# RWKV scan: where the value transposes, the masks and the reciprocals stand in a turn

## What was changed

The values of turn i+1 are transposed in the tail of turn i, right before that lane's `result`, into PSUM columns 384 to 511 of both banks of the lane's first pair, and ScalarE copies them to `vv` behind `uu`; the head no longer has that step. VectorE takes all masks of a lane (`tm`, `bt`, `mt`, `at`) and then `td` and `ti` before it goes to the other lane; ScalarE takes `kt` with `lt` and `qt`; where both lanes' scores are made in the head, TensorE makes both of a lane's scores before the other lane's. The reciprocals are made in four pieces of half the width, one behind each of the four levels.

```diff
@@ steps of the engines
+        def turned_values(g):
+
+            return psw[g][0][:, :, 2 * RW + 2 * C:2 * RW + 4 * C].rearrange("p b (m x) -> p b m x", x=C)
@@ ScalarE
+            def values_in(n, g):
+                turned_s[g].wait(act, n, "v")
+                values_s[g].mark(act.activation(quad(vv[g]), turned_values(g), ACT.Copy))
...
                     act_s[g].mark(act.activation(quad(qt[g]), turned_bank(g, 0), ACT.Copy, scale=-0.5))
-                for g in at_work(i):
                     pe_s[g].wait(act, i, "K")
                     dve_s[g].wait(act, i, "at" if lanes[g][i].out else "mt")
                     act_s[g].mark(act.activation(quad(kt[g]), turned_bank(g, 1), ACT.Copy))
-                for g in at_work(i):
-                    pe_s[g].wait(act, i, "V")
-                    act_s[g].mark(act.activation(vv[g][:], bank(g, 0, 1), ACT.Copy))
...
                         act_s[g].mark(act.activation(uu[g][:], bank(g, 0, 0), ACT.Copy))
                     for g in group:
+                        if g in at_work(i + 1):
+                            values_in(i + 1, g)
@@ TensorE
+            def values_turned(i, g):
+
+                copy_s[g].wait(pe, i, "vs")
+                pe.sem_inc(turn, 1)
+                turned_s[g].mark(each_turned(lambda pairs: psw[g][0][:, pairs, 2 * RW + 2 * C:2 * RW + 4 * C], vs[g]))
...
             def of_values(i, g):
-                act_s[g].wait(pe, i, "v")
+                act_s[g].wait(pe, i, "qt")
                 dve_s[g].wait(pe, i, "mt")
...
                 act_s[g].wait(pe, i, "u")
                 pe.sem_inc(turn, 1)
+                if g in at_work(i + 1):
+                    values_turned(i + 1, g)
                 if u.out:
                     pe_s[g].mark(each_term(g, 1, uu[g], bt[g], True, False, True))
...
                         with_rates(i, g)
-                for g in both:
-                    if not (g == 0 and goes_ahead(i - 1)):
                         turned_keys(i, g)
                         scores(i, g, 1, ks)
-                for g in both:
-                    dve_s[g].wait(pe, i, "bt" if lanes[g][i].out else "td")
-                    act_s[g].wait(pe, i, "qt")
-                    copy_s[g].wait(pe, i, "vs")
-                    pe.sem_inc(turn, 1)
-                    pe_s[g].mark(each_turned(lambda pairs: bank(g, 0, 1)[...], vs[g]))
...
                     act_s[g].wait(pe, i, "kt")
-                    dve_s[g].wait(pe, i, "at" if lanes[g][i].out else "mt")
+                    dve_s[g].wait(pe, i, "ti")
@@ VectorE
-            def inverse(n, g):
+            def inverse(n, g, half):
+                pairs = slice(half * PAIRS // 2, (half + 1) * PAIRS // 2)
                 prep_s[g].wait_last(v, n)
-                gi_s[g].mark(v.reciprocal(ginv[g][:], lanes[g][n].cur))
+                gi_s[g].mark(v.reciprocal(ginv[g][:, pairs], lanes[g][n].cur[:, pairs]))
...
                     dve_s[g].mark(v.tensor_tensor(quad(tm[g]), wide(g, 0, KEY), mask(u.z, M_NEG1_ST, four), ALU.mult))
+                    if u.out:
+                        dve_s[g].mark(v.tensor_tensor(quad(bt[g]), wide(g, 0, RHO), mask(u.z, M_NEG_INCL, four), ALU.mult))
+                    pe_s[g].wait(v, i, "K")
+                    dve_s[g].mark(v.tensor_tensor(quad(mt[g]), wide(g, 1, KEY), mask(u.z, M_STRICT, four), ALU.mult))
+                    if u.out:
+                        dve_s[g].mark(v.tensor_tensor(quad(at[g]), wide(g, 1, RHO), mask(u.z, M_INCL, four), ALU.mult))
                     dve_s[g].wait(v, i, "tt_m")
                     dve_s[g].mark(v.tensor_tensor(td[g][:], tm[g][:], b.unit[:].unsqueeze(1).to_broadcast(small), ALU.add))
...
-                for g in both:
-                    u = lanes[g][i]
-                    pe_s[g].wait(v, i, "K")
-                    dve_s[g].mark(v.tensor_tensor(quad(mt[g]), wide(g, 1, KEY), mask(u.z, M_STRICT, four), ALU.mult))
...
-                for g in at_work(i + 1):
-                    inverse(i + 1, g)
-                for s in LEVELS[:-1]:
+                for n, s in enumerate(LEVELS[:-1]):
...
+                    if n // 2 in at_work(i + 1):
+                        inverse(i + 1, n // 2, n % 2)
```

More of the change, by code:

```diff
@@ L1038, in steps @@
             return [Turns(sem(f"rws_{name}{g}"), [names(u) for u in lanes[g]]) for g in range(2)]
-        pe_s = steps("pe", lambda u: ["Q", "K", "V", "M", f"X{LEVELS[0]}", f"Y{LEVELS[0]}"]
+        pe_s = steps("pe", lambda u: ["Q", "K", "M", f"X{LEVELS[0]}", f"Y{LEVELS[0]}"]
                      + [x + str(s) for s in LEVELS[1:] for x in ("X", "Y")]
                      + (["A", "R", "U"] if u in lanes[1] else ["R", "A", "U"]) + (["B", "O"] if u.out else ["S"]))
-        dve_s = steps("dve", lambda u: ["tt_m", "td", "ti"] + ["bt"] * u.out + ["mt"] + ["at"] * u.out
+        dve_s = steps("dve", lambda u: ["tt_m"] + ["bt"] * u.out + ["mt"] + ["at"] * u.out + ["td", "ti"]
                       + [f"ti{s}" for s in LEVELS[:-1]] + [f"td{LEVELS[-2]}", "td_half", "td_end"]
                       + ["share"] * bool(u.boundary) + ["s1", "s2"] * (not u.out) + ["share"] * (u.boundary == 0) + ["run", "fwd"] * (u.boundary is not None))
-        act_s = steps("act", lambda u: ["lt", "qt", "kt", "v"] + [f"x{LEVELS[-1]}"] + ["r", "u"] + ["out"] * u.out)
+        act_s = steps("act", lambda u: ["lt", "qt", "kt"] + [f"x{LEVELS[-1]}"] + ["r", "u"] + ["out"] * u.out)
         prep_s = steps("prep", lambda u: ["p"] + ["rho"] * u.out + ["kf", "q", "k"])
@@ L1052, in phase_rwkv_scan @@
             [sem(f"rws_{name}{g}") for g in range(2)] for name in ("mask_in", "turned_in", "inverse_in", "product_in"))
-        gi_s = steps("gi", lambda u: ["gi"])
+        turned_s = steps("turned", lambda u: ["v"])
+        values_s = steps("values", lambda u: ["v"])
+        gi_s = steps("gi", lambda u: ["gi0", "gi1"])
         copy_s = steps("copy", lambda u: ["vs", "pd"] + ["ro"] * u.out)
@@ L1117, in prepare @@
                 g_.sem_inc(turn_g, 1)
-                gi_s[g].wait(g_, n, "gi")
+                gi_s[g].wait(g_, n, "gi1")
                 g_.sem_inc(turn_g, 1)
@@ L1161, in _ @@
                 copy_s[g].start(act)
+                values_s[g].start(act)
                 values(0, g)
+                values_in(0, g)
                 keys(0, g)
@@ L1196, in _ @@
                     for g in group:
+                        if g in at_work(i + 1):
+                            values_in(i + 1, g)
+                    for g in group:
                         if lanes[g][i].out:
@@ L1207, in _ @@
                 pe_s[g].start(pe)
+                turned_s[g].start(pe)
             def heads():
@@ L1257, in with_rates @@
                 act_s[g].wait_last(pe, i)
+                values_s[g].wait(pe, i, "v")
                 pe.sem_inc(turn, 1)
@@ L1351, in _ @@
             pe.wait_ge(state_in, 3)
+            for g in at_work(0):
+                values_turned(0, g)
             for i in range(n_turns):
@@ L1356, in _ @@
                         with_rates(i, g)
-                for g in both:
-                    if not (g == 0 and goes_ahead(i - 1)):
                         turned_keys(i, g)
                         scores(i, g, 1, ks)
-                for g in both:
-                    dve_s[g].wait(pe, i, "bt" if lanes[g][i].out else "td")
-                    act_s[g].wait(pe, i, "qt")
-                    copy_s[g].wait(pe, i, "vs")
-                    pe.sem_inc(turn, 1)
-                    pe_s[g].mark(each_turned(lambda pairs: bank(g, 0, 1)[:, 2 * pairs:2 * pairs + 2, :].rearrange("p m x -> p (m x)"), vs[g]))
                 for g in both:
@@ L1431, in _ @@
                 gi_s[g].start(v)
-                inverse(0, g)
+                for half in range(2):
+                    inverse(0, g, half)
             for st in (run[1], back, fwd):
@@ L1447, in _ @@
                     dve_s[g].mark(v.transpose(ti[g][:].rearrange("p m x -> p (m x)"), td[g][:].rearrange("p m x -> p (m x)")))
-                    if u.out:
-                        dve_s[g].mark(v.tensor_tensor(quad(bt[g]), wide(g, 0, RHO), mask(u.z, M_NEG_INCL, four), ALU.mult))
-                for g in both:
-                    u = lanes[g][i]
-                    pe_s[g].wait(v, i, "K")
-                    dve_s[g].mark(v.tensor_tensor(quad(mt[g]), wide(g, 1, KEY), mask(u.z, M_STRICT, four), ALU.mult))
-                    if u.out:
-                        dve_s[g].mark(v.tensor_tensor(quad(at[g]), wide(g, 1, RHO), mask(u.z, M_INCL, four), ALU.mult))
-                for g in at_work(i + 1):
-                    inverse(i + 1, g)
-                for s in LEVELS[:-1]:
+                for n, s in enumerate(LEVELS[:-1]):
                     for g in both:
```

## What the kernel has to compute

```python
rw = centred_conv3(rw.reshape(B, rows, GRID_W, -1), lp["rwkv_conv"], 2).reshape(B, T, -1)
y_a, rwkv_s = rwkv_branch(rw, rwkv_s0, lp, need_out)    # bidirectional RWKV-7 scan
...
merged = jax.nn.sigmoid(gate_a) * (y_a @ lp["w_branch_a"]) + jax.nn.sigmoid(gate_b) * (y_b @ lp["w_branch_b"])
x = x + gt1 * out_x
x = x + gt2 * peer_ffn(modulate(rmsnorm(x, norm2_g[i]), sh2, sc2), peer_wq[i], peer_keys[i], peer_u[i], peer_v[i])
```

## The kernel as it stood

| | |
|---|---|
| time, median of 3 | 962.33 us |
| the profiled execution: its time, its span | 958.34 us, 956.5 us |
| PE, PEld, DVE, ACT, POOL busy in the span | 72%, 43%, 54%, 27%, 37% |
| scan turns: first and last level product | 401.1 us, 637.6 us |
| granted TensorE clock, 480 to 510 us | 0.94 |
| granted TensorE clock, 510 to 540 us | 0.77 |
| DVE busy, 510 to 540 us | 18.56 of 30 us |
| DMA share, 510 to 540 us and 650 to 700 us | 0.01 and 0.79 |

### Profiler output for the unedited kernel

The page is one execution under the profiler, slowest core; times in us unless marked ns, Lnnn a source line. Parts: engine busy times, 40 slices in busy tenths (PEclk is TensorE's granted clock), DMA queues, the critical chain, the costliest instruction groups (busy, mean ns, idle before and its releaser), DMA issues. The chain is left out here.

```text
span 956.5 us, 16809 instructions; the slowest of 8 cores (945.8 to 956.5 us)
## 1 busy us (share of the span) xinstructions
PE 690.7 (72%) x6710; PEld 407.7 (43%) x6710; DVE 515.9 (54%) x1060; ACT 259.2 (27%) x598; POOL 356.5 (37%) x365
## 2 busy tenths in 40 slices
PE   5869886495999968588878877867760655657665
PEld 3248675254345424477667666753330211111111
DVE  1396668623743669666665656515339634333333
ACT  0544232112302577233332322213310210011001
POOL 0123545110020009444554434312006787777620
PEclk9879998888899998688998777858885799998998
DMA  8962665614410540500000000009808899999991
GB/s 243 331 183 87 199 199 175 199 40 153 154 61 1 177 132 26 176 2 3 2 1 3 1 2 2 2 1 311 284 13 243 268 318 319 331 332 326 326 326 32
DMA packets 38302, 143.07 MB, mean 150 GB/s; under 512 B 6424, under 2 KB 7960, under 8 KB 35296
## 3 DMA queue, kind: packets, MB, share of 16 engines
q1 hardware_dynamic: 19808, 75.11, 24.8%
q0 software_dynamic: 18432, 67.12, 21.7%
HBM read 141.95 MB, written 0.26 MB: 149 GB/s over the span
## 5 line engine op out<-in xcount | busy, mean ns | idle before, releaser
L2733 PE MATMUL ps_y<-v_rows,weighted_token_of 128*64 128x512 f32 x256 | 131.9, 650 | 103.3 <-DMA v_rows<-in_v,slot_expert 51.3
L2688 DVE SCALAR_TENSOR_TENSOR u_rows<-u_rows,h_rows 128x1024 f32<-128x1024 f32 x64 | 77.9, 1226 | 108.4 <-DMA u_rows<-in_u,slot_expert 83.2
L2733 PEld LDWEIGHTS ps_y<-v_rows,weighted_token_of 128*64 128x64 f32 x256 | 32.9, 145 | 201.8 <-issue 158.2
L1136 POOL TENSOR_TENSOR lm<-lt,rwkv_masks 128x256 f32<-128x256 f32 x85 | 61.1, 726 | 125.6 <-PE ps_rs L1221 80.0
L2679 POOL DMA_INDIRECT u_rows<-in_u,slot_expert x64 | 70.6, 1103 | 94.5 <-DVE slot_expert L2621 68.2
L2679 POOL DMA_INDIRECT v_rows<-in_v,slot_expert x64 | 77.2, 1207 | 32.6 <-PE ps_y L2733 18.1
L632 DVE SCALAR_TENSOR_TENSOR vM<-vM,silu_x 128x1024 f32<-128x1024 f32 x32 | 55.2, 1741 | 30.6 <-DMA vM<-in_ada_rows 30.5
L300 POOL TENSOR_TENSOR win_lo<-win_ring,win_hi 128x1024 fp32r<-128x1024 f32 x9 | 23.6, 2624 | 101.2 <-ACT win_hi L343 101.2
L1181 ACT ACTIVATE xd<-ps_rs 128x256 f32<-128x256 f32 x85 | 32.6, 383 | 103.6 <-PE ps_rs L1221 87.4
L1462 DVE TENSOR_TENSOR ti<-ti,ps_rs 128x256 f32<-128x256 f32 x68 | 27.5, 405 | 54.7 <-PE ps_rs L1221 54.7
L1221 PE MATMUL ps_rs<-ti,lm 64*64 64x64 f32 x1088 | 50.6, 244 | 7.4 <-DVEq L1466 5.4
(11 more groups left out here) (478 smaller groups left out, 1443.6 us busy)
## 6 DMA issues: line engine op xcount, KB each, us to landing
vM<-in_ada_rows SPq DMA_DIRECT2D x32, 512.0 KB, 4.6
wide<-in_w_wide SPq DMA_DIRECT2D x8, 2048.0 KB, 14.3
gate_w<-in_w_wide SPq DMA_DIRECT2D x10, 1024.0 KB, 6.3
win_ring<-in_w_rw SPq DMA_DIRECT2D x14, 512.0 KB, 6.2
fX<-in_ada_w SPq DMA_DIRECT2D x2, 2048.0 KB
x_slots<-in_x_slots SPq DMA_DIRECT2D x1, 2048.0 KB, 16.8
h_f<-in_ada_w SPq DMA_DIRECT2D x1, 2048.0 KB
ada_row<-in_ada_rows SPq DMA_DIRECT2D x4, 512.0 KB
```

The source lines that it names most:

```text
L1136: off = g_.tensor_tensor(lm[g][:], lt[g][:], mask(1 - lanes[g][i].z, M_OFF + n, [P, PAIRS, C]), ALU.mult)
L2688: v.scalar_tensor_tensor(out=u[:, s % RU], in0=u[:, s % RU], scalar=1.0, in1=b.h2_rows[:], op0=ALU.mult, op1=ALU.mult, accum_out=dots[:, s ...
L2733: mm = pe.matmul(ps_y[k][0:TO, :], lhs[:, s // GROUP % 2, s % GROUP], vv[:, s % RV, k * (D // 2):(k + 1) * (D // 2)], start=(s == 0), stop ...
```

## On the chip

The changed kernel takes 951.72 us (median of 13 runs, 947.93 to 956.18) where the kernel before took 961.89 us beside it (13 runs, 956.22 to 977.65).

The account below looks back on a forecast made before the run. The prediction took the scan as bound by a chain passing from engine to engine, not any one engine. Head gains less tail and reciprocal losses left 5 to 6 us over nine turns, so 962.3 becomes 956 us, range 945 to 967.

Parts of the forecast that it names:

- The head: Scan turn from first mask to first level product: 2.1 us shorter in a slot turn, 1.7 us in a context turn.
- The tail: Moved transposes between the wait for `uu` and `result` give back 1.1 us a slot turn, about 0.4 us a context turn.
- The reciprocals: Four pieces of about 0.87 us in level gaps of about 1.04 us lose 0.4 us a turn, 0.8 in context turns.
- Net: Head gain less tail and reciprocal losses: 0.5 to 0.6 us in each of nine turns, 5 to 6 us.
- What lies behind the scan: Transfers behind the scan should move up with it, so 962.3 becomes 956 us.
- The other side: Slower case, near 968 us: reciprocals delay each of four levels by about 0.3 us more in all nine turns.

## Looking back

### Why the total held and some of its terms did not

The prediction was 956 us, within 945 to 967, 5 to 6 us faster; measured were 951.72 us, a ratio of 0.9902, so 9.4 us. Direction and range held; the gain was nearly twice the forecast. Below, a turn's head runs from its first mask to its first level product, its levels from there to the first final correction of `td`, its tail from there to the next turn's first mask; sums are over the nine turns, as a mean of eight cores in one profiled execution of each kernel. **The main cause of the gain: ahead of the scan's first level product in each of nine turns stood the value transposes with their copies, and the masks that the value products wait for (`mt`) came last, behind both lanes' other steps; the change moved the first into the tail and the second to the front.** The nine heads fell from 58.7 to 40.0 us; 8.8 us of that came back in tail and levels.

- **The head** was forecast as 2.1 us less in a slot turn and 1.7 in a context turn, 17.3 us in all (5 x 2.1 + 4 x 1.7). Measured: 18.7 us, and 5.92 to 3.85 us in the slot turn that was read. The mechanism held, and the size in the turns in between; the forecast gave all turns of a kind the same value, and the ends differ. The first turn lost 3.2 us (8.8 to 5.6), the eighth and the ninth 1.5 and 1.9 us, so that context turns gave 9.0 us where 6.8 were forecast, slot turns 9.6 where 10.5 were. The gain has two sources, both shown in the stages by undoing them: with the value step alone put back the head was 11.4 us longer (the kernel took 955.94 us, an interval of 0.9880 to 0.9958 that overlaps the whole change's), with masks, keys and scores alone put back in their old order it was 5.1 us longer (960.01 us, 0.9939 to 1.0004, clear of it). Their sum is 16.5 of 18.7 us; the other 2.2 us are saved by either of the two alone. Net of the tail and the levels, the order of the masks is the larger: 5.9 us of scan, against 3.1 us for the moved values. Masks, keys and scores weren't told apart from one another.
- **The tail** was forecast to give back 1.1 us in a slot turn and 0.4 in a context turn, 7.1 us in all. Measured: 5.2 us. The mechanism is shown: with the transposes moved behind the lane's last product, and nothing else changed, the nine tails fell from 78.2 to 72.7 us (73.0 before the change), though 3.1 us came back in the heads and the time did not fall (952.98 us). The price of a turn was about right (0.8 us in the first three slot turns, where the mean tail went from 11.35 to 12.18 us; 0.5 us in the context turns); the count was off. The prediction took 1.1 us in all five slot turns, but behind the eighth turn only lane 0 has a next one, and behind the ninth none: 3 x 1.1 + 0.4 + 4 x 0.4 = 5.3 us.
- **The reciprocals** are the term that was mis-sized most. The prediction said that in one piece they cost nothing where they stood, and that in four pieces they would lose 0.4 us in a slot turn and 0.8 in a context turn, 5.2 us in all. With the reciprocals put back whole, the levels of the second to the seventh turn were about 0.3 us a turn shorter, in context and slot turns alike, some 2 us in all; the time (952.69 us, 0.9765 to 1.0017) can't tell it from zero. Two things were misread. A piece takes 0.91 us, and the gaps that it meets were 0.83 to 1.04 us, not 1.04 at every level, so the pieces just about fill them. And the last piece does end just ahead of the final correction (542.84 against 542.76 us in the timeline), but the correction had 0.48 us of idle time in front of it before, which took up half of the piece; a context turn lost no more than a slot turn (0.35 and 0.29 us). The levels grew by 3.6 us in all; most of the other 1.6 us lie in the first and the eighth turn, and why stays open.
- **Net**, the three terms give 17.3 - 7.1 - 5.2 = 5.0 us, which would be 957 us rather than 956, and the stages gave 18.7 - 5.2 - 3.6 = 9.9 us. Of the 4.9 us between, 1.4 lie in the head, 1.9 in the tail and 1.6 in the levels. All three errors point the same way, and none cancels another; that the range held owes much to its width.
- **What lies behind the scan** was said to move up with it. It did: the scan ends 9.8 us earlier (645.9 to 636.1 us, mean of eight cores), and from there to the core's end it is 305.6 us before and 305.2 us after; the kernel is 9.4 us faster.
- **The other side** named reciprocals that hold up each of four levels by 0.3 us more, with 968 us. The levels grew by 0.4 us a turn in all, not by 1.2.

TensorE's clock is no rival for the head's gain: at the same granted clock the heads differ as much. On core 3 the fourth context turn's head took 5.62 us before and 3.88 us after, both at 1.00 (2.4 GHz), and the second slot turn's 5.92 and 3.85 us, both at 0.50 (1.2 GHz). Over the whole scan the mean granted clock of eight cores was 0.81 before and 0.83 after.

### What to carry to other kernels

Where engines hand work round, cut a repeated turn at two or three starts that every version has, and add up the stretches over all turns and cores: for this change the stages showed 18.7 us gained and 8.8 us given back behind a difference of 9.4. They come from one profiled execution: here scan and time agree to half a microsecond, but in four variants of the change they differ by 0.3 to 3.4 us, so a difference of a few microseconds needs the times as well. Work that is moved out of a head is not free where it lands: look for what waits for the instruction behind it, and count the turns in which it lands there. Where work is moved into gaps, price only what reaches past the gap.

### What was not expected of the hardware

VectorE's sum of two SBUF tensors took more than twice its usual time beside a GpSimd instruction, and this is most of what the head of a context turn lost when the transposes were moved behind the lane's last product. In that kernel a context turn's head took 4.70 us instead of 3.86. Its `td` sum started 0.02 us behind lane 0's `lm` product on GpSimd, while the one of lane 1 started 0.24 us ahead of its own `lm`, at 448.57 us:

```profile
446.28 0.73 POOL L1142 TENSOR_TENSOR lm<-lt,rwkv_masks 128x256 f32<-128x256 f32 x1 [1.46 <-ACT lt L1181]
446.30 0.98 DVE L1468 TENSOR_TENSOR td<-tm,unit 128x256 f32<-128x256 f32 x1
...
448.33 0.41 DVE L1468 TENSOR_TENSOR td<-tm,unit 128x256 f32<-128x256 f32 x1
...
448.57 0.76 POOL L1142 TENSOR_TENSOR lm<-lt,rwkv_masks 128x256 f32<-128x256 f32 x1 [1.56 <-ACT lt L1181]
```

0.98 us against 0.41 us, with the same shape; the longer one ends 0.27 us behind the end of GpSimd's instruction (447.28 against 447.01 us). So it goes in 22 of the 24 heads of the second to the fourth turn on eight cores (0.92 to 0.98 us, and 0.28 us behind GpSimd's end). In the other two the sum started first, by less than 0.01 us (core 0, 437.02 us) and by 0.06 us (core 1, 443.39 us), and took 0.42 us, and `lm` took 1.00 and 0.95 us instead of 0.73. In the whole change the same sum takes 0.41 to 0.42 us in all 24; in the slot turn read it starts 0.25 us ahead of `lm` (525.63 against 525.88 us). The Trainium skill, SBUF — State Buffer, section "SBUF: two separate sides", says that a VectorE instruction with two SBUF inputs and a GpSimd instruction that reads SBUF share a port pair as an exclusive lock, held by whichever starts first. The rows agree: the one that started second waited, though hardly when it started near the end of the other (`lm` at 448.57 us, 0.24 us behind the sum: 0.76 us).
